# The prefix's sums of squares in TensorE's program: all four quarters ahead of the prefix projection

## What was changed

TensorE's program had the sums of quarters 0 and 1 ahead of the loop over the projection, and those of quarters 2 and 3 inside it, ahead of its third tick (unit 2). Now all four stand ahead of the loop. No other engine's program is edited.

```diff
-                mean_square(0)
-                mean_square(1)
+                for q in range(NQ):
+                    mean_square(q)
 
                 open_rot = None
                 for t in range(TICKS):
                     d = PT_DENSE[t]
-                    if t == 2:
-                        mean_square(2)
-                        mean_square(3)
                     if d[0] == "x":
                         e.wait_ge(s_ut, 2 * (conv_p_units[d[1]][1] + 1))
                         xbc("p", d[1], conv_p_units, UTp)
```

## The computation

```python
def rmsnorm(x, g, eps=NORM_EPS):
    xf = x.astype(jnp.float32)
    y = xf * lax.rsqrt(jnp.mean(xf * xf, axis=-1, keepdims=True) + eps)
    return (y * g.astype(jnp.float32)).astype(x.dtype)
...
    u = rmsnorm(h, g_mix[i])
    proj = u @ w_in[i]
    q, k, v, z, xbc, dt_raw, g_a, g_s = jnp.split(proj, offsets, axis=-1)
```

## Where the time went without the edit

| | |
|---|---|
| median of 3 runs | 2556.72 us (2554.88 to 2557.14) |
| the profiled execution | 2557.05 us |
| span of its slowest core (core 1) | 2555.5 us |
| spans of the 8 cores | 2550.6 to 2555.5 us |
| TensorE busy over the span | 2330.4 us (91%) |
| TensorE busy from 0 to 420 us | 339.39 us |
| VectorE busy from 0 to 420 us | 236.94 us |
| ScalarE busy from 0 to 420 us | 146.35 us |
| mean granted TensorE clock, 0 to 420 us | 0.91 |
| quarters of the prefix, from issue (3.3 to 4.7 us) to landing | 11.7 / 23.8 / 36.5 us (min / median / max) |

### Its profile

How to read it: one execution, slowest core, us unless ns; L and a number is a source line. 1 busy time by engine, 2 the same in 40 slices (tenths; PEclk the granted TensorE clock), 3 DMA queues, 4 the chain that set the end, 5 groups by cost and what they waited for, 6 DMA issues and landing times.

```text
span 2555.5 us, 34425 instructions; the slowest of 8 cores (2550.6 to 2555.5 us)
## 1 busy us (share of the span) xinstructions
PE 2330.4 (91%) x11906; PEld 1102.3 (43%) x11906; DVE 1199.0 (47%) x1964; ACT 797.7 (31%) x1590; POOL 357.5 (14%) x422
## 2 busy tenths in 40 slices
PE   5799798777788699999999999999999999999995
PEld 3444444333344344444444444444444444444442
DVE  4658554667767666622223334132232321323768
ACT  2363213767798766611111110000000000011332
POOL 0000000011023300000002421202111111023400
PEclk8899899888899899999999999999999999999997
DMA  8655524112122032134447428343334434464503
GB/s 245 136 128 132 101 52 83 34 34 50 34 40 44 18 66 51 34 67 82 75 88 174 99 52 131 67 83 73 77 72 77 83 66 83 77 105 76 90 1 132
DMA packets 35193, 205.29 MB, mean 80 GB/s; under 512 B 4176, under 2 KB 6608, under 8 KB 14544
## 3 DMA queue, kind: packets, MB, share of 16 engines
q0 software_dynamic: 23936, 159.13, 34.6%
q1 hardware_dynamic: 11088, 43.96, 5.3%
HBM read 352.62 MB, written 8.39 MB: 141 GB/s over the span
## 4 chain that ended last, share of the span: by engine, by line
PE 78%; DVE 9%; ACT 6%; issue 5%; DMA 0%; DVEq 0%; ACTq 0%; POOLq 0%; SPq 0%; POOL 0%
PE pb L531 57%; PE pb L862 12%; DVE arena L1301 4%; ACT pb L1083 1%; DVE arena L1299 1%; PE pb L697 1%; ACT arena L1069 1%; PE pb L779 1%; ACT L1069 1%; DVE arena L1322 1%; ACT arena L964 1%; PE pb L796 1%; PE pb L788 1%; PE pb L777 1%; ACT arena L1016 1%
## 5 line engine op out<-in xcount | busy, mean ns | idle before, releaser
L531 PE MATMUL pb<-arena 128*128 128x512 bf16 x7872 | 1768.3, 385 | 28.0 <-DVE arena L1322 18.4
L531 PEld LDWEIGHTS pb<-arena 128*128 128x128 bf16 x7872 | 773.5, 99 | 965.2 <-issue 89.6
L862 PE MATMUL pb<-arena 128*128 128x512 bf16 x1408 | 304.9, 379 | 6.7 <-DVE arena L1574 6.7
L1217 ACT ACTIVATE arena<-pb 128x512 f32<-128x512 f32 x88 | 52.2, 598 | 784.5 <-DVE pb L1554 784.4
L862 PEld LDWEIGHTS pb<-arena 128*128 128x128 bf16 x1408 | 137.3, 98 | 174.2 <-issue 9.5
L1538 DVE TENSOR_TENSOR arena<-pb,arena 128x512 f32<-128x512 f32 x192 | 132.8, 692 | 153.4 <-PE pb L862 153.0
L1554 DVE TENSOR_TENSOR pb<-pb,arena 128x512 f32<-128x512 f32 x120 | 83.5, 699 | 253.0 <-PE pb L531 252.3
L1301 DVE SCALAR_TENSOR_TENSOR arena<-arena 128x1024 f32<-128x1024 f32 x132 | 178.6, 1353 | 14.8 <-DVE arena L1301 0.9
L1574 DVE TENSOR_TENSOR arena<-pb,arena 128x512 bf16<-128x512 f32 x88 | 60.9, 692 | 244.4 <-PE pb L531 244.4
L1755 POOL TENSOR_TENSOR arena<-arena 128x512 f32<-128x512 f32 x88 | 111.1, 1264 | 234.1 <-ACT arena L1217 234.1
L1187 ACT ACTIVATE arena<-pb 128x512 f32<-128x512 f32 x64 | 38.2, 597 | 244.9 <-PE pb L531 244.8
(11 more groups left out here) (205 smaller groups left out, 1945.3 us busy)
## 6 DMA issues: line engine op xcount, KB each, us to landing
arena<-w_in POOLq DMA_DIRECT2D x56, 1024.0 KB, 9.1
arena<-w_gate POOLq DMA_DIRECT2D x22, 1024.0 KB, 9.0
arena<-w_up POOLq DMA_DIRECT2D x22, 1024.0 KB, 9.0
arena<-w_down POOLq DMA_DIRECT2D x20, 1024.0 KB, 8.8
arena<-xpq SPq DMA_DIRECT2D x4, 2048.0 KB, 23.8
arena<-xq SPq DMA_DIRECT2D x4, 2048.0 KB, 13.5
arena<-x SPq DMA_DIRECT2D x8, 1024.0 KB, 11.3
arena<-w_ssd_br POOLq DMA_DIRECT2D x8, 1024.0 KB, 9.2
```

Of the source, the lines that this page charges most:

```text
L531: ins = e.matmul(out=bk[:, 0:MW], lhsT=wb[:, k, cb * 128:(cb + 1) * 128], rhs=(src[k][:, tg * MW:(tg + 1) * MW] if src is MG else src[:, k ...
L862: ins = e.matmul(out=bk[:, 0:MW], lhsT=wdn[:, k, cb * 128:(cb + 1) * 128], rhs=ACTT[:, ring + k, tg * MW:(tg + 1) * MW], start=(k == 0), s ...
```

## Measured

New time over old: 0.9928, so faster.

The changed kernel takes 2537.77 us (2538.90 in a further execution) where the kernel before took 2556.93 us on the same chip. The ratio of the two is 0.9928, 95% interval 0.9905 to 0.9952: about 18 us, or 0.7%, faster, with 12 to 24 us inside the interval.

A forecast was written before the change was run, and what follows sets the result against it. The order of TensorE's work was taken to bind the relay of the first 90 us. Removed wait 18.41 - 2.75 = 15.7 us, clock adding nothing: 2556.7 - 15.7, about 2541 us, 8 times in 10 between 2535 and 2548.

The forecast's parts named there:

- The removed wait, 15.7 us: ScalarE's third square of quarter 2: its 18.41 us wait falls to quarter 1's 2.75, so it starts 15.7 us earlier.
- The moved units fill a gap: Projection units 0 and 1 start behind the fourth sum at 57, end at 64 to 67, filling TensorE's 9.15 us wait.
- The clock, entered as zero: TensorE's clock: up to 1.7 us lost per moved quarter, up to 2.5 us back at the third unit; nothing added.
- It reaches the end: Behind the third unit every wait follows from this chain, so the 15.7 us shift reaches the end, about 2541 us.
- The other side: Clock stays at half through both sums and moved units: third unit near 83, 2559 us; slower by over 0.2% 0.02.

## Review

### Why the prediction was right, and which term it had too small

**Main cause of the measured outcome.** The chain that the first projection waits for is: ScalarE squares a quarter, TensorE sums it, ScalarE takes the root, VectorE the reciprocal and the products. TensorE's program had put two projection units between the sums of quarter 1 and quarter 2; they wait for the normed quarter 1. So TensorE stood 9.2 us, ran the units in 9.84 us, and ScalarE's third square of quarter 2, whose buffer TensorE had yet to read, waited 18.41 us. With the sums first that square waits 1.26 us, the sums of quarter 2 start at 40.61 instead of 56.7, and the projection's third unit starts at 65.77 instead of 81.80. Of some 18.7 us (mean over the cores, last store against last store) about 5 us are the clock's and about 13 to 14 us the order's. The clock's part was measured by itself: with the old order, but TensorE kept busy in both gaps by 36 matmuls each that nobody needs, the square still waited 15.64 us and the last store came 5.3 us earlier. The order's part is the difference, as no run has the new order at the old clock. With only the sum of quarter 3 put back behind the units, where a gap of 9.15 us and a reduced clock behind it (0.70) remain, the kernel still gained 11.5 us by the ratio of the times (0.9955); some 2.8 us of that are the full clock of the two units, and 1.0 us that of the six behind the gap (22.37 us).

**The removed wait, 15.7 us.** The prediction took ScalarE's wait for the sums of quarter 2 (18.41 us), less the like wait of quarter 1 (2.75 us), and moved the rest of the chain up by the difference. The third unit came 16.0 us earlier on the slowest cores, of which the one after had begun its first sum 0.8 us later; over all cores it is 17.0 us, from the end of quarter 1's sums to the third unit. The step holds, and its term was about 1.3 us too small. The wait that stayed was 1.26 us and not 2.75: quarter 1, which the prediction took as the like case, ran its sums in part at half clock (8.63 us), and on two cores where they ran at full clock (7.14 us) its wait was 1.26 us before the change too. So this shortfall is the clock's as well. What the prediction didn't see either is that its 15.7 us held some clock already: of the 9.84 us of the two units 2.8 were half clock, and with TensorE kept busy ahead of them, in the old order, they took 7.07.

**The moved units fill a gap.** Said: they start near 57, end at 64 to 67, and use time in which TensorE waits for the last quarter. Measured: 56.45 to about 63.5, ahead of the third unit at 65.77. They are not cheaper for it but off the chain. Half of the move is not half of the gain: with unit 0 alone left ahead of the sums, TensorE still stood 9.21 us ahead of it, and the third unit came only 4.0 us earlier, since the first unit brings the whole wait for the normed quarter with it.

**The clock, entered as zero: the mis-sized term.** The prediction let a loss of up to 1.7 us for each moved quarter stand against a return of up to 2.5 us and added nothing. The loss did not come: the sums of quarters 2 and 3 took 7.14 us each, as at 1.00 before (7.07 and 7.14; the prediction's 6.89 is the part of such a run that lay in its stretch). Quarter 1's slow sums came behind 2.94 us of idling, the moved ones behind 1.66 and 1.72 us; the difference is just what ScalarE took to load the function table for its first root (1.28 us). The return came in full: the six units behind the wait took 20.88 instead of 23.35 us. With 17.0 us of removed wait and 2.3 us of return (mean of the cores) the first convolution came 19.2 us earlier, the last store 18.7, and the time is 2537.8 us instead of 2541, inside the range. The profile before held both terms: the granted clock was 0.52 behind 9.15 us of idling, while a shorter wait was part of the forecast, and quarter 3's third square waited 1.26 us. The Trainium skill, "TensorE: Matmul & The Clock Gate", in its section on the HAM clock gate, says that the slow level is the default and that activity releases it. The traces agree: 0.50 behind idle times of 9.2 and of 5.70 us, 1.00 behind those of 1.4 to 2.25 us; behind 2.94 us it was 0.50 on some cores and 1.00 on others. In the kernel before it was back at 1.00 from 87 us on, 5 us into the third unit and those behind it.

**It reaches the end.** Said from the chain, and so it was: -16.9 us at the last normed quarter, -19.2 at the first convolution, -18.8 at the value projection of the core's own tokens, -18.7 at the last store. No load took it back, nor did an earlier load bring it: with the loads of the core's own rows held back from 65.7 to 81.6 us, the kernel took 2539.1 us, and the last store still came 18.7 us earlier than before.

**The other side.** That the clock would stay at half through the sums and the moved units, for 2559 us, did not happen. Behind the 1.66 us of idling ahead of the moved sums the clock stood at 1.00, and stayed there to the third unit.

### To carry to other kernels

Where an engine's program holds both links of a relay and work that waits for the relay's later results, a wait in that work holds back all links behind it: put the links first. It costs least where the work then fits into a wait that remains, as the two units did here. Read the price from the engine that starves (here ScalarE's 18.41 us against 1.26 for the same step of the last round), not from the length of the work that stands in the way or from TensorE's idle time, and follow the time at which the next stage starts. Where a gap of TensorE closes, the slow start of the matmuls behind it can come back too (2.5 us here); enter that as a term of its own.

### What the runs showed of the hardware

After idle times of 9.15 us the first 13 matmuls of the third unit ran in 5.2 us at a granted clock of 0.52; after 2.25 us the same unit kept 1.00. After 5.70 us, with a unit run in the old gap, the mean clock over the idle stretch was still 0.86, but 0.50 at the start of the unit behind it, so that an idle time shorter by 3.5 us saved nothing of the slow start (23.34 us for the six units against 23.35).

Behind one and the same idle time the clock could go either way. In the kernel before, quarter 1's sums began behind 2.94 us of idling on all eight cores. On cores 4 and 6 they ran at 1.00, on the other six they were at 0.50 in the first microseconds; core 1 and core 4:

```profile
29.20 8.63 PE L697 MATMUL pb<-arena 128*128 128x256 f32 x32 [2.94 <-ACT arena L992]
...
29.10 7.14 PE L697 MATMUL pb<-arena 128*128 128x256 f32 x32 [2.94 <-ACT arena L992]
```

With the sum of quarter 3 put back it was five cores of eight that ran them in 7.14 us, though the program is the same up to there. So two cores, or two executions, can differ by 1.4 to 3.0 us at this place with nothing changed.

Keeping TensorE busy with matmuls that nobody needs was worth 4 to 5 us in this kernel (4.1 by the times, ratio 0.9984, 0.9973 to 0.9994; 5.3 by the last store), with no other change: 36 matmuls of 128x512, which took 7.93 us, in each of two gaps of 9.2 us.
